# Attention head norm: the epsilon term is added to the squared output tile by GpSimd, and the tile's sum takes one TensorE product

### Which function is being tuned?

```python
def rmsnorm(x, g):
    xf = x.astype(jnp.float32)
    y = xf * lax.rsqrt(jnp.mean(xf * xf, axis=-1, keepdims=True) + EPS) * g.astype(jnp.float32)
    return y.astype(x.dtype)

def diff_attend(q, keys, values, mask, lam):
    s = ...                                  # scores of both maps, masked
    p = jax.nn.softmax(s, axis=-1)
    a = p[:, :, 0] - lam * p[:, :, 1]
    ...                                      # a times the values

    # in diff_mixer
    o = rmsnorm(o, subln) * (1.0 - lam_init)
    return o.reshape(bsz, length, B_V_W).astype(x.dtype) @ w_out
```

### Which lines change?

`out_sum` makes one product with ones for every tile. For a prompt tile it now waits for GpSimd, which first multiplies the identity by the epsilon column into the buffer of the tile's rstd (`RNO`), when that buffer is free and the column is there, and then, when ScalarE has squared the tile, adds this diagonal to the squares in place. Summed with ones over the partitions, the diagonal gives the epsilon of each query. The sample tile is as before. In GpSimd's program the gain product of slab 0 of the head after next now stands behind the fourth tile's addition, and that of slab 1 behind the last tile's. Two semaphores of the start stage are also made one, in which the steps are counted.

```diff
--- before.py
+++ after.py
@@ -256,8 +256,7 @@
     l_dv = Steps(nc, "lam_vector")
     l_ac = Steps(nc, "lam_scalar")
     l_pe = Steps(nc, "lam_pe")
-    n_ln = Steps(nc, "rstd_ln")
-    n_rs = Steps(nc, "rstd_done")
+    n_ln = Steps(nc, "rstd_steps")
     pads = Steps(nc, "pads_set")
     N_CONST, N_ROWS = 5, 17
 
@@ -511,7 +510,7 @@
                              scale=1.0 / D, bias=EPS).then_inc(n_ln.sem, 1)
         nc.scalar.activation(RSTD[:, SEQ:T], PS[:, 2, 0:NS], ACT.Ln, scale=1.0 / D, bias=EPS).then_inc(n_ln.sem, 1)
         act.wait_ge(n_ln.sem, n_ln.at(1))
-        nc.scalar.activation(RSTD[:, 0:T], RSTD[:, 0:T], ACT.Exp, scale=-0.5).then_inc(n_rs.sem, 1)
+        nc.scalar.activation(RSTD[:, 0:T], RSTD[:, 0:T], ACT.Exp, scale=-0.5).then_inc(n_ln.sem, 1)
         act.wait_ge(g_dve.sem, g_dve.at(4))
         nc.scalar.activation(GT[0][:, :, :], GT[0][:, :, :], ACT.Exp, scale=-1.0).then_inc(g_act.sem, 1)
         nc.scalar.activation(GT[2][:, :, :], GT[1][:, :, :], ACT.Abs).then_inc(g_act.sem, 1)
@@ -541,7 +540,7 @@
         dve.wait_ge(g_act.sem, g_act.at(0))
         step(nc.vector.tensor_tensor(WBL[:, :, :], WBR[:, :, :], WBH[:, :, :].bitcast(F32), ALU.subtract))
         step(nc.vector.memset(BA[:, :, :], 0.0))
-        dve.wait_ge(n_rs.sem, n_rs.at(0))
+        dve.wait_ge(n_ln.sem, n_ln.at(2))
         dve.wait_ge(g_pe.sem, g_pe.at(0))
         dve.wait_ge(gp, 80)
         nc.vector.tensor_tensor(grouped(BAF[:, :]), banks(4), grouped(RSTD[:, :]), ALU.mult).then_inc(g_bf.sem, 1)
@@ -1761,6 +1760,7 @@
     b_tc = Steps(nc, "probs_t_copied", NT)
     b_pv = Steps(nc, "att_out", NT + 1)
     b_oc = Steps(nc, "att_out_copied", 2 * NT + 2)
+    b_oe = Steps(nc, "att_out_squares_with_eps", 2 * NT)
     b_os = Steps(nc, "att_out_sum", NT + 1)
     b_on = Steps(nc, "att_out_rstd", 2 * NT + 2)
     b_mi = Steps(nc, "att_mix", NT + 1)
@@ -1972,14 +1972,14 @@
         mm.then_inc(b_pv.sem, 1)
 
     def out_sum(pe, h, p):
-        pe.wait_ge(b_oc.sem, b_oc.at(h, 2 * p + 2))
         i = out_tile(p)
         w = tile_width(i)
-        mm = nc.tensor.matmul(PS[:, 6, SUMS:SUMS + w], ONES[:, :], SQO[p % 2][:, 0:w], start=True, stop=i == NT)
         if i < NT:
-            mm = nc.tensor.matmul(PS[:, 6, SUMS:SUMS + w], SC[:, i, 3, 0:1].to_broadcast([P, P]), IDENT[:, :],
-                                  start=False, stop=True)
-        mm.then_inc(b_os.sem, 1)
+            pe.wait_ge(b_oe.sem, b_oe.at(h, 2 * i + 2))
+        else:
+            pe.wait_ge(b_oc.sem, b_oc.at(h, 2 * p + 2))
+        nc.tensor.matmul(PS[:, 6, SUMS:SUMS + w], ONES[:, :], SQO[p % 2][:, 0:w], start=True, stop=True
+                         ).then_inc(b_os.sem, 1)
 
     def att_first_head_tensor(pe):
         for s in range(3):
@@ -2583,16 +2583,29 @@
         scale_slab(pool, att_slab(0, 1, 0), G_KV)
         scale_slab(pool, att_slab(0, 1, 1), G_MIX1)
 
+        def squares_with_eps(h, i):
+            p = i if i < SAMPLE_AT else i + 1
+            diag, sq = RNO[p % 2][:, :], SQO[p % 2][:, :]
+            pool.wait_ge(b_mi.sem, b_mi.at(h, max(p - 1, 0)))
+            pool.wait_ge(b_av.sem, b_av.at(h, 4 * i + 3))
+            nc.gpsimd.tensor_tensor(diag, IDENT[:, :], SC[:, i, 3, 0:1].to_broadcast([P, P]), ALU.mult).then_inc(b_oe.sem, 1)
+            pool.wait_ge(b_oc.sem, b_oc.at(h, 2 * p + 2))
+            pool.wait_ge(b_oe.sem, b_oe.at(h, 2 * i + 1))
+            nc.gpsimd.tensor_tensor(sq, sq, diag, ALU.add).then_inc(b_oe.sem, 1)
+
         def body(j, a):
-            if is_head(j, a, H - 1):
-                return
-            end = is_head(j, a, H - 2)
-            scale_slab(pool, att_slab(j, a + 1, 2), G_KV)
-            if end:
-                pool.wait_ge(w_scaled.sem, w_scaled.at(att_slab(j, a + 1, 2).n))
-                scale_slab(pool, att_slab(j, a + 2, 0), None)
-            else:
-                scale_slab(pool, att_slab(j, a + 2, 0), G_KV)
+            h = 2 * j + a
+            last, end = is_head(j, a, H - 1), is_head(j, a, H - 2)
+            if not last:
+                scale_slab(pool, att_slab(j, a + 1, 2), G_KV)
+            for i in range(NT):
+                squares_with_eps(h, i)
+                if i == 3 and end:
+                    pool.wait_ge(w_scaled.sem, w_scaled.at(att_slab(j, a + 1, 2).n))
+                    scale_slab(pool, att_slab(j, a + 2, 0), None)
+                elif i == 3 and not last:
+                    scale_slab(pool, att_slab(j, a + 2, 0), G_KV)
+            if not last and not end:
                 scale_slab(pool, att_slab(j, a + 2, 1), G_MIX1)
 
         over_heads(pool, body)
```

### What does the profiler show before the change?

One profiled execution on the slowest core, in us unless ns is written; L12 is line 12 of the kernel. 1 busy time (PEld: TensorE's weight loads), 2 busy tenths in 40 slices (PEclk: granted clock), 3 DMA queues, 4 the chain that ended last, 5 costly groups with the idle time before them and its releaser, 6 DMA issues. The chain is left out here.

```text
span 3506.3 us, 59936 instructions
## 1 busy us (share of the span) xinstructions
PE 3292.3 (94%) x23951; PEld 3147.2 (90%) x23951; DVE 1518.9 (43%) x2295; ACT 1131.2 (32%) x2096; POOL 611.6 (17%) x421
## 2 busy tenths in 40 slices
PE   5899889888979999999999999999989999999998
PEld 4888878887869999999999888888879999999998
DVE  2545555555537232222224555555557222322222
ACT  3444444445431211111113354444451311111111
POOL 0212221222112311222113000000002311122210
PEclk7999999999979999999999999999999999999999
DMA  2010101011001111111111222222211111111111
GB/s 88 20 38 21 38 26 33 26 33 32 27 20 42 43 43 49 49 43 43 49 43 37 84 64 63 68 60 59 60 32 43 48 43 43 49 49 43 43 48 64
DMA packets 255565, 157.90 MB, mean 45 GB/s; under 512 B 10016, under 2 KB 252082, under 8 KB 255282
## 3 DMA queue, kind: packets, MB, share of 16 engines
q1 hardware_dynamic: 255306, 154.08, 15.2%
HBM read 133.39 MB, written 18.42 MB: 43 GB/s over the span
## 5 line engine op out<-in xcount | busy, mean ns | idle before, releaser
L203 PE MATMUL ps<-x_hi,w_hi 128*128 128x364 f32 (+1 forms) x2304 | 544.3, 344 | 3.6 <-issue 2.6
L203 PE MATMUL ps<-x_lo,w_hi 128*128 128x364 f32 (+1 forms) x2304 | 508.6, 329 | 0.0
L203 PE MATMUL ps<-x_hi,w_lo 128*128 128x364 f32 (+1 forms) x2304 | 507.6, 329 | 0.0
L193 DVE TENSOR_TENSOR w_lo<-w_raw,w_hi 128x1024 fp32r<-128x1024 f32 x200 | 288.4, 1442 | 474.3 <-ACT w_hi L189 474.3
L189 ACT ACTIVATE w_hi<-w_raw 128x1024 fp32r<-128x1024 f32 x200 | 211.7, 1059 | 817.2 <-PE ps L203 593.4
L183 POOL TENSOR_TENSOR w_raw<-w_raw,params 128x1024 f32<-128x1024 f32 x120 | 235.6, 1964 | 1226.1 <-DMA w_raw<-in_w_in_a 451.8
L203 PEld LDWEIGHTS ps<-x_hi,w_hi 128*128 128x128 f32 x2304 | 395.9, 189 | 31.7 <-issue 12.3
L203 PEld LDWEIGHTS ps<-x_lo,w_hi 128*128 128x128 f32 x2304 | 400.2, 189 | 0.0
L203 PEld LDWEIGHTS ps<-x_hi,w_lo 128*128 128x128 f32 x2304 | 400.0, 189 | 0.0
L1636 DVE TENSOR_TENSOR acc<-ps,acc 128x1092 f32<-128x1092 f32 x128 | 165.6, 1294 | 435.4 <-PE ps L203 435.4
L203 PE MATMUL ps<-hidden_hi,w_hi 128*128 128x364 f32 (+1 forms) x1536 | 339.3, 329 | 0.0
(11 more groups left out here) (365 smaller groups left out, 5121.5 us busy)
## 6 DMA issues: line engine op xcount, KB each, us to landing
w_raw<-in_w_up SPq DMA_DIRECT2D x64, 512.0 KB, 3.9
w_raw<-in_w_down SPq DMA_DIRECT2D x64, 512.0 KB, 3.4
w_raw<-in_w_in_a SPq DMA_DIRECT2D x32, 512.0 KB, 4.1
w_raw<-in_w_kv SPq DMA_DIRECT2D x16, 512.0 KB, 3.8
cache_pages<-in_cache_k SPq DMA_DIRECT2D x128, 64.0 KB, 1.9
cache_pages<-in_cache_v SPq DMA_DIRECT2D x128, 64.0 KB, 1.9
x_in<-in_x_prompt SPq DMA_DIRECT2D x8, 512.0 KB, 4.0
state_sample<-in_state_delta SPq DMA_DIRECT2D x8, 512.0 KB, 4.0
```

Of the source, the lines that this page charges most:

```text
L193: nc.vector.tensor_tensor(WL[s.slot][:, :, :], RAW[s.slot][:, :, :], WH[s.slot][:, :, :].bitcast(F32), ALU.subtract).then_inc(w_lo.sem, 1)
L203: mm = nc.tensor.matmul(PS[:, bank + g, 0:WIDTH[g]], wt, x[:, k, g * GRP:g * GRP + WIDTH[g]], start=(k == 0 and t == 0), stop=(k == chunks ...
```

### How long did it take before?

| | |
|---|---|
| median of 3 runs | 3514.18 us |
| runs | 3508.65 to 3519.09 us |
| span of the profiled execution | 3506.3 us |
| mean granted TensorE clock | 0.973 |
| TensorE matmul busy | 3292.3 us (94%) |
| TensorE weight load busy | 3147.2 us (90%) |
| VectorE busy | 1518.9 us (43%) |
| ScalarE busy | 1131.2 us (32%) |
| GpSimd busy | 611.6 us (17%) |

### Did it help?

Run time stayed within half a per cent, down by 0.3%.

The changed kernel takes 3500.81 us (median of 15 runs, 3495.72 to 3506.46). The kernel before, run 15 times in the same comparison, takes 3509.32 us (3504.66 to 3519.91). The ratio is 0.997 with a 95% interval of 0.996 to 0.998: faster by 7 to 14 us, by medians by 8.5 us. The time lies in the forecast range, at its lower end; the difference is twice the 4 us of the forecast.

The account below looks back on a forecast made before the run. TensorE was taken to bound the attention stage. Per head, 1.8 us won less about 1.2 us of waits gave 4 us over seven heads, with the last head cancelling: 3510 us, range 3500 to 3521.

Parts of the forecast that it names:

- TensorE sets the pace in the attention stage: Attention stage: TensorE is busy 78.95 of 80 us, so work removed from it and waits before it count nearly in full.
- The removed product is worth 0.22 us, 64 of them 14 us: Prompt tiles' sums: one product fewer on TensorE per tile, about 0.22 us each, 8 tiles by 8 heads, together 14 us.
- 0.6 us of new latency: Between a prompt tile's square and its sum: GpSimd's addition with semaphore hops delays the sum by about 0.6 us, an estimate.
- feared slow start from a semaphore: GpSimd's register-computed waits in the head loop: 1.0 us latency, about 2.6 us a head, about 3520 us; slower overall: 0.16.
- where it was placed: Near a head's end: three sums with little slack come up to 0.55, 0.35 and 0.3 us later, about 1.2 us a head.
- eight (1.8) less 1.2: Each of seven heads: eight removed products win 1.8 us, against about 1.2 us of added waits.
- In the last head, gain and added latency about cancel: Last head, where no projection work fills the gaps: removed products and added latency about cancel, so no net gain.
- 3510 us, a gain of 4: Whole kernel: 3510 us predicted, from a gain of 4 us over seven heads and about none in the last.
- The weight scaling that moves is used much later, so I charge nothing for it: GpSimd's weight scaling moved behind the additions: its result is used much later and GpSimd is nearly always idle, so no charge.

Follow-up runs that it names:

- run 15: Not a label but part of "run 15 times": the kernel before, unchanged, was measured 15 times, median 3509.32 us.

### Why the gain was twice the forecast, and not for the reason forecast

The main cause of the measured gain is a part of the change that the forecast priced at nothing: the later place of a GpSimd weight scaling. With that one operation moved and everything else as before, the kernel took 3501.8 us against 3513.0 us of the kernel before (ratio 0.9975, 0.9962 to 0.9987), as much as the whole change (3500.8 against 3509.3 us, 0.997, 0.996 to 0.998). With both weight scalings of a head moved as in the change, and still both products of the sum, it took 3502.8 against 3510.9 us (0.9979, 0.9966 to 0.9992); by the ratios the new arithmetic adds about 3 us to that, and the intervals overlap. With everything changed but that scaling run as soon as its weights land, the kernel took 3518.1 us, slower than before (1.0016, 1.0006 to 1.0026); there GpSimd's addition to the squares also queues behind the scaling. Put right behind the fifth tile's addition, where it meets at most a VectorE operation that is already running, the scaling cost nothing (3502.4 us, 0.9975, 0.9963 to 0.9987).

- **"TensorE sets the pace in the attention stage": right.** It is busy 78 of 80 us there after the change too.
- **"The removed product is worth 0.22 us, 64 of them 14 us": the size was right, the count too high.** From the first to the second sum of a head it went from 8.02 to 7.80 us. With the product merely left out the kernel was about 10.5 us faster (ratio 0.997, 0.9959 to 0.9981), not 14, though the interval reaches 14. Its trace has the reason: behind the sixth prompt tile's sum the next projection product waits for VectorE's eviction anyway (it starts 0.76 us behind the sum, after 0.27 us idle, and the distance to the seventh sum is 8.12 us for 7.98 before), so that product gives nothing, and the last head was no shorter either.
- **"0.6 us of new latency": right.** It is 0.64 us (0.16 from the square's end to GpSimd's start, 0.48 for the addition). The feared slow start from a semaphore did not occur. It costs where it was placed: the stretch that ends with the sixth prompt tile's sum went from 7.33 to 7.77 us, and that from the seventh to the eighth from 5.07 to 5.28, both with one product less in them. In heads without a collision, products and latency together come to -0.21, -0.22, -0.22 (the third sum, taken as the others, since the clock hides it), -0.23, +0.44, +0.02, +0.21, -0.13 and +0.07 us: 0.27 us a head, 2 us in seven heads where 4 were forecast. That is seven products that count (1.54 us) less 1.3 us of waits, where the forecast had eight (1.8) less 1.2.
- **"In the last head, gain and added latency about cancel": wrong.** It went from 58.45 to 61.21 us, 2.8 us more. About half of that is the added wait: the stretches from the fourth to the fifth prompt tile's sum, from the fifth to the sixth and from the seventh to the eighth, all at full clock in both kernels, went from 6.17 to 6.76, 4.95 to 5.53 and 3.68 to 3.99 us, 1.5 us together with one product less in each. The other half is the clock: a run of 14 value products took 1.73 us before and 3.16 us after, with the granted clock 1.00 there before and 0.52 after. With the product left out and no wait added those three stretches took 6.17, 4.95 and 3.46 us, but the 14 products 3.06. With both products kept and only scaling moved the last head took 59.6 us, so differences of 1 us in it need none of the new arithmetic.
- **"3510 us, a gain of 4": the sum missed by half.** Two terms were too good (2 us from products and latency, not 4; a loss of 2.8 us in the last head, not zero), and the term left out, 5 to 13 us in the run that has it alone, more than made up for both. Part of the distance in absolute time is the start: the forecast counted from a median of three runs, 3514.2 us, and fifteen have 3509.3.
- **"The weight scaling that moves is used much later, so I charge nothing for it": the step that failed.** By the run with it alone it was worth about 9 us (ratio 0.9975, 5 to 13 by the interval). The forecast asked when the result is needed, and not whom the operation disturbs while it runs. Before, GpSimd's scaling (1.9 us) started when its weights landed, in five of seven heads just ahead of or among VectorE's operations before an eviction. A VectorE addition that takes 1.28 us alone took 2.98, a multiplication of 1.36 took 2.77, and the stretch from the fifth to the sixth sum took 7.9 to 8.6 us in place of 7.33: 4.9 us in excess. With the scaling alone moved, all seven heads had 7.33 or 7.34. With the whole change VectorE's worst case there is 1.58 us, and TensorE's wait for that eviction fell from 3.5 to 0.6 us in all.

The collision looks like a blocking, not a sharing: GpSimd's operation ran from 2112.06 to 2113.96 at its usual length, and VectorE's, begun at 2112.13, came 1.7 us late, while with VectorE first it is GpSimd that takes 2.95 us for 1.90. The Trainium skill, page "SBUF — State Buffer", section "Who interferes with whom", states that GpSimd and VectorE have a port pair of the on-chip memory in common, held for a whole instruction by whichever comes first, and that a VectorE operation with two inputs there contends with a GpSimd operation that reads it. By that rule the scaling's place in time should have had a price in the forecast; this trace agrees, in both orders.

What stays open is how much of the gain each collision makes. The profiled executions bear out 2.6 us of the stage (about 2 from the arithmetic, 3.7 from the collisions, as 1.2 of the 4.9 us come back from GpSimd's new operations, less 2.8 in the last head), and the medians differ by 8.5. Likewise the moved scaling alone shows 4.9 us in its stretch and measures 5 to 13, and with both scalings moved that stretch shortens by only 1.3 us while the kernel measures 3 to 12. So that the later place makes the gain is shown by the runs; that the wait for the eviction is all of it is not. The profiled run of before was 3508.7 us, a little under its median (they reach 3519.9), and the profiled run of the changed kernel at 3504.7 us among its slower ones, so part is the choice of run. The third to fourth sum, where the clock falls, takes 10.1 to 14.4 us a head in the kernel before from one head to the next, and two of the kernels entered the stage 5 us earlier than before with the same code ahead of it. A lower clock of the whole execution does not explain the gain of the moved scaling: of the runs made side by side, those of the kernel before with a mean granted clock of 0.971 took 3513.6 us in the mean (five runs) and those with only that scaling moved 3504.2 (four); at 0.972 it is 3513.0 (three) against 3501.3 (three), at 0.974 3504.9 (three) against 3501.0 (two). Where the slower executions lose their time was not seen, as each kernel has one trace.

### What carries over to other kernels?

When an operation moves, ask what the other engines run at its old and at its new time, not only when its result is used: here one 1.9 us operation a head, on an idle engine and far off the critical path, was worth as much as the whole change, while the 64 products that the change was about, less the waits that came with their removal, gave 2 to 3 us at most. Before pricing such a move, look in the trace for operations of the neighbouring engine that take much longer than their own kind (2.98 us beside 1.28), and see who waits behind them. And test an unwanted side of a change alone: one added wait in the old kernel gave as much as the whole change without any of the new arithmetic.

### What was not expected of the hardware?

Taking work from TensorE can go with a lower clock. In the last head, which has idle gaps, the kernels that make one product less per sum had the granted clock fall near the end. Here are, of the kernel before and then of the changed one, the 5 us before about the start of the sixth prompt tile's sum, a stretch inside the group of value products that follows (busy time of TensorE, its weight loads, VectorE, ScalarE, GpSimd, then granted clock, DMA), and that group itself:

```profile
2601.00:2606.00 5.00, 2.82 (x23) 2.63 (x23) 3.62 (x8) 4.11 (x10) 0.00 (x0) 1.00 0.00 0
...
2607.50:2609.50 2.00, 1.89 (x18) 1.70 (x15) 0.30 (x1) 1.10 (x2) 0.00 (x0) 1.00 0.03 8
...
2607.66 1.73 PE L1963 MATMUL ps<-probs_t,v_token 128*128 128x128 f32 x14
```
```profile
2596.00:2601.00 5.00, 2.07 (x20) 1.88 (x17) 3.50 (x8) 3.85 (x9) 0.92 (x1) 1.00 0.00 0
...
2602.00:2605.50 3.50, 3.29 (x17) 3.00 (x15) 0.35 (x1) 1.27 (x3) 0.00 (x0) 0.52 0.00 0
...
2602.13 3.16 PE L1963 MATMUL ps<-probs_t,v_token 128*128 128x128 f32 x14
```

TensorE was busy 2.82 of the 5 us before and 2.07 after, and then had the full clock (1.00) and about half of it (0.52). In the changed kernel part of the gap is the added wait. But with the product merely left out TensorE was busy 2.59 of the 5 us that end at the sixth sum, and the group is slow too:

```profile
2596.34 3.06 PE L1963 MATMUL ps<-probs_t,v_token 128*128 128x128 f32 x14
```

The same 14 records take 1.8 times as long, as at the lower level of the clock, 1.2 in place of 2.4 GHz. The stretch from the sixth to the seventh prompt tile's sum in this head was 3.88 us in all three kernels with both products and 5.2 to 5.6 us in all five with one product. These are eight traces, one of each kernel; that the missing work is the reason is inferred from them. The Trainium skill, page "TensorE: Matmul & The Clock Gate", section "What's actually happening", has these two levels and says that the clock follows how busy the array has been; the rows agree.
